# Dilated attention: unscaled weights, sums joined in the mixture, and half of the turned copies on another engine

**Profile.** How to read it: one execution, slowest core, us unless ns; L and a number is a source line. 1 busy time by engine, 2 the same in 40 slices (tenths; PEclk the granted TensorE clock), 3 DMA queues, 4 the chain that set the end, 5 groups by cost and what they waited for, 6 DMA issues and landing times.

```text
span 2764.1 us, 42750 instructions
## 1 busy us (share of the span) xinstructions
PE 2720.5 (98%) x15918; PEld 2275.9 (82%) x15918; DVE 1216.5 (44%) x2066; ACT 1263.1 (46%) x1929; POOL 1169.0 (42%) x470
## 2 busy tenths in 40 slices
PE   7999999999999999999999999999999999999999
PEld 6876888888888776888888889998887688889987
DVE  6276114555123564125553067770315511467731
ACT  5366335555245465345554244442426543544442
POOL 3313553444444215553444544445332245454553
PEclk9999999999999999999999999999999999999999
DMA  6200333332334101342333332323431123323332
GB/s 181 88 13 13 92 106 103 106 92 92 106 111 124 39 13 47 92 135 84 96 91 107 111 95 92 106 95 103 133 101 47 50 65 98 122 92 98 100 107 84
DMA packets 331000, 250.77 MB, mean 91 GB/s; under 512 B 36774, under 2 KB 298614, under 8 KB 330870
## 3 DMA queue, kind: packets, MB, share of 16 engines
q1 hardware_dynamic: 328392, 247.63, 29.5%
q10 hardware_dynamic: 2478, 1.39, 0.2%
HBM read 246.52 MB, written 2.70 MB: 90 GB/s over the span
## 4 chain that ended last, share of the span: by engine, by line
PE 87%; DVE 4%; ACT 3%; issue 2%; DVEq 2%; POOL 1%; SPq 1%; ACTq 0%; DMA 0%; POOLq 0%
PE pair L2058 67%; PE pair L2481 9%; PE pair L2295 2%; PE pair L2333 1%; PE pair L2179 1%; PE pair L2351 1%; DVE wlo L1724 1%; PE pair L2402 1%; PE pair L2419 1%; PE pair L2366 1%; PE pair L2168 1%; POOL wlo L603 0%; DVE x L1352 0%; POOL wlo L619 0%; ACT whi L1058 0%
## 5 line engine op out<-in xcount | busy, mean ns | idle before, releaser
L596 POOL TENSOR_TENSOR wlo<-raw,whi 128x2048 fp32r<-128x2048 f32 x163 | 759.3, 4658 | 967.7 <-ACT whi L712 946.9
L2058 PE MATMUL pair<-hh,whi 128*128 128x512 f32 x1600 | 628.4, 393 | 1.0 <-POOL wlo L603 1.0
L2058 PE MATMUL pair<-hl,whi 128*128 128x512 f32 x1600 | 624.4, 390 | 0.0
L2058 PE MATMUL pair<-hh,wlo 128*128 128x512 f32 x1600 | 623.9, 390 | 0.0
L712 ACT ACTIVATE whi<-raw 128x2048 fp32r<-128x2048 f32 x167 | 319.7, 1915 | 436.3 <-PE pair L2058 425.2
L2058 PEld LDWEIGHTS pair<-hh,whi 128*128 128x128 f32 x1600 | 301.2, 188 | 70.0 <-issue 4.8
L2058 PEld LDWEIGHTS pair<-hh,wlo 128*128 128x128 f32 x1600 | 301.2, 188 | 63.2
L2058 PEld LDWEIGHTS pair<-hl,whi 128*128 128x128 f32 x1600 | 301.2, 188 | 61.0
L603 POOL TENSOR_TENSOR wlo<-raw,whi 128x256 fp32r<-128x256 f32 x128 | 101.2, 827 | 264.9 <-ACT whi L712 144.9
L2481 PE MATMUL pair<-hh,whi 128*128 128x256 f32 x576 | 166.3, 289 | 2.5 <-DVE tmp L1752 2.2
L2481 PE MATMUL pair<-hl,whi 128*128 128x256 f32 x576 | 162.9, 283 | 0.0
(11 more groups left out here) (408 smaller groups left out, 5494.2 us busy)
## 6 DMA issues: line engine op xcount, KB each, us to landing
raw<-in_w_in SPq DMA_DIRECT2D x118, 512.0 KB, 4.0
raw<-in_w_up SPq DMA_DIRECT2D x88, 512.0 KB, 4.5
raw<-in_ffn_w_gate SPq DMA_DIRECT2D x44, 512.0 KB, 4.0
raw<-in_ffn_w_up SPq DMA_DIRECT2D x44, 512.0 KB, 4.6
raw<-in_w_down SPq DMA_DIRECT2D x40, 512.0 KB, 4.1
raw<-in_ffn_w_down SPq DMA_DIRECT2D x40, 512.0 KB, 4.1
raw<-in_w_out SPq DMA_DIRECT2D x24, 512.0 KB, 4.2
raw<-in_w_proj_nsa SPq DMA_DIRECT2D x16, 256.0 KB, 4.0
```

The source lines that it names most:

```text
L596: pool.tensor_tensor(wlo[:, s, :], raw[:, s, :], whi[:, s, :].bitcast(f32), ALU.subtract).then_inc(lo_ready, 1)
L2058: o = pe.matmul(out, l, r, start=start and first, stop=stop and last)
```

**Starting point.**

| what | us |
|---|---|
| time, median of 3 runs (2768.31 to 2771.53) | 2771.06 |
| the profiled execution's own time | 2765.86 |
| its span | 2764.1 |
| TensorE busy | 2720.5 |
| VectorE busy | 1216.5 |
| ScalarE busy | 1263.1 |
| GpSimd busy | 1169.0 |

**Reference program.**

```python
s = s - slopes[:, None, None, None] * dist[None]
s = jnp.where(valid, s, -jnp.inf)
lse = jax.nn.logsumexp(s, axis=-1)
p = jnp.exp(s - lse[..., None]).astype(v.dtype)
o = jnp.einsum('nhbqk,nhbkd->nhbqd', p, vblk)
...
# _dilated_mixture, over the three groups g
alpha = jax.nn.softmax(jnp.stack(lses, axis=0), axis=0)
o = jnp.stack(outs, axis=0) * alpha[..., None].astype(outs[0].dtype)
return o.transpose(1, 2, 0, 3, 4).reshape(B, T, NB_WIDTH)
```

**Patch.** The weights of the dilated attention stay divided by nothing: the pass on VectorE with its reciprocals goes, and transposes follow the exponentials directly. Copies of turned weights alternate between ScalarE (even steps) and VectorE (odd steps), each with a semaphore of its own. The logarithm and its subtraction go. Instead the negated maxima and the row sums are each turned by twelve transposes and copied, in the first and the second of the projections that follow; the factors are the exponentials of the differences of the maxima, divided by the sum over the three groups of exponential times row sum. Left out below are the tiles' allocations, the names of the semaphores, and a helper that is no longer used.

```diff
@@ -1218,7 +1215,7 @@
                 act.wait_ge(S.dil_transposed, a + 1)
                 if a >= 2:
                     act.wait_ge(S.dil_pv, a - 1)
-                act.activation(bPT[:, a % 2], bank[4 + a % 2][:, :].rearrange("p (h c) -> p h c", h=2), ACT.Copy).then_inc(S.dil_copied, 1)
+                act.activation(bPT[:, 0], bank[4][:, :].rearrange("p (h c) -> p h c", h=2), ACT.Copy).then_inc(S.dil_copied, 1)
 
             def back_in_order(u):
 
...
@@ -1230,13 +1227,12 @@
             for a in range(ND):
                 if 1 <= a < ND - 1:
                     dil_exp(a + 1)
-                dil_copy(a)
+                if a % 2 == 0:
+                    dil_copy(a)
                 if 2 <= a < 6:
                     upper_quarter(DIL_UNITS[8][0] + 1, DIL_UNITS[8][1], a - 2)
                 if a - 1 in DIL_END:
                     back_in_order(DIL_END.index(a - 1))
-            act.drain()
-            act.activation(lse[:, :], bstat[:, 1, :], ACT.Ln).then_inc(S.ln_done, 1)
             back_in_order(5)
             def alpha_upper(t):
 
...
@@ -1277,16 +1273,16 @@
                     alpha_upper(1)
                 if u < 5:
                     upper(v + 1, s)
-                if u == 0:
-                    act.wait_ge(S.lseT_done, 1)
-                    for g in range(3):
-                        dil = ORDER[g]
-                        o = act.activation(lseT[:, g].rearrange("p (l r) -> p r l", r=dil),
-                                           bank[4 + g][0:4, :].rearrange("p (r l) -> p r l", r=dil), ACT.Copy)
-                    o.then_inc(S.lseT_ready, 1)
                 if u == 1:
                     act.wait_ge(S.mx_ready, 1)
                     act.activation(alp[:, :, :], alp[:, :, :], ACT.Exp).then_inc(S.aexp_done, 1)
+                if u < 2:
+                    act.wait_ge(S.statT_done, u + 1)
+                    for g in range(3):
+                        dil = ORDER[g]
+                        o = act.activation((statT, sumT)[u][:, g].rearrange("p (l r) -> p r l", r=dil),
+                                           bank[4 + g][0:4, :].rearrange("p (r l) -> p r l", r=dil), ACT.Copy)
+                    o.then_inc(S.statT_ready, 1)
                 if u == 3:
                     alpha_upper(2)
                     alpha_upper(3)
...
@@ -1887,16 +1883,12 @@
                                                      -1.0, 3e38, ALU.add, ALU.min, bstat[:, 0, col:col + 1])
                 o.then_inc(S.dil_biased, 1)
 
-            def dil_scale(a):
-
-                g, t, i, tiles = DIL[a]
-                dve.wait_ge(S.dil_exp, a + 1)
-                dve.reciprocal(dil_cols(2, g, t, tiles), dil_cols(1, g, t, tiles))
-                dve.drain()
-                pr = bP[:, a % 3].rearrange("p h (i k) -> p h i k", i=len(tiles))
-                by = dil_cols(2, g, t, tiles).rearrange("p h (i o) -> p h i o", o=1).broadcast_to([P, 2, len(tiles), WIN // len(tiles)])
-                dve.tensor_tensor(pr, pr, by, ALU.mult).then_inc(S.dil_scaled, 1)
-
+            def dil_copy(a):
+
+                dve.wait_ge(S.dil_transposed, a + 1)
+                if a >= 2:
+                    dve.wait_ge(S.dil_pv, a - 1)
+                dve.tensor_copy(bPT[:, 1], bank[5][:, :].rearrange("p (h c) -> p h c", h=2)).then_inc(S.dil_copied_dve, 1)
 
             for u in range(9):
                 g, c = DIL_KIND[u]
...
@@ -1909,9 +1901,6 @@
                     dve.wait_ge(S.dtab_set, 1)
                     dil_bias(0)
                     dil_bias(1)
-                    dve.drain()
-                    dil_scale(0)
-                    dil_scale(1)
                 tile(v, s, 1)
                 if c < 2 or g > 0:
                     to = (bqT, bkT)[c][:, g, 1] if c < 2 else bvT[:, g - 1, 1]
...
@@ -1925,13 +1914,10 @@
                     dve.wait_ge(S.bqk_act, 3)
                     dve.tensor_copy(bv0[HD:P, 4:7], bv0[0:HD, 1:4]).then_inc(S.bqk_dve, 1)
             for a in range(ND):
-                if a >= 2:
-                    dil_scale(a)
+                if a % 2:
+                    dil_copy(a)
                 if a + 2 < ND:
                     dil_bias(a + 2)
-
-            dve.wait_ge(S.ln_done, 1)
-            dve.tensor_tensor(lse[:, :], lse[:, :], bstat[:, 0, :], ALU.subtract).then_inc(S.lse_ready, 1)
 
             def alpha_lower(t):
 
...
@@ -1991,21 +1977,25 @@
                     dve.tensor_copy(to.rearrange("p (c r) -> p r c", r=8), bank[2 * s + 1][:, :].rearrange("p (r c) -> p r c", r=8)).then_inc(S.aqk_dve, 1)
                 dve.drain().then_inc(dve_read, 1)
                 if u == 0:
-                    dve.wait_ge(S.lseT_ready, 1)
-                    dve.tensor_tensor(mz[:, 0], lseT[:, 0], lseT[:, 1], ALU.max)
+                    dve.wait_ge(S.statT_ready, 1)
+                    dve.tensor_tensor(mz[:, 0], statT[:, 0], statT[:, 1], ALU.min)
                     dve.drain()
-                    dve.tensor_tensor(mz[:, 0], mz[:, 0], lseT[:, 2], ALU.max)
+                    dve.tensor_tensor(mz[:, 0], mz[:, 0], statT[:, 2], ALU.min)
                     dve.drain()
                     for g in range(3):
-                        o = dve.tensor_tensor(alp[:, g], lseT[:, g], mz[:, 0], ALU.subtract)
+                        o = dve.tensor_tensor(alp[:, g], mz[:, 0], statT[:, g], ALU.subtract)
                     o.then_inc(S.mx_ready, 1)
                 if u == 1:
                     dve.wait_ge(S.aexp_done, 1)
-                    dve.tensor_tensor(mz[:, 1], alp[:, 0], alp[:, 1], ALU.add)
+                    dve.wait_ge(S.statT_ready, 2)
+                    for g in range(3):
+                        dve.tensor_tensor(sumT[:, g], sumT[:, g], alp[:, g], ALU.mult)
                     dve.drain()
-                    dve.tensor_tensor(mz[:, 1], mz[:, 1], alp[:, 2], ALU.add)
+                    dve.tensor_tensor(sumT[:, 0], sumT[:, 0], sumT[:, 1], ALU.add)
                     dve.drain()
-                    dve.reciprocal(mz[:, 0], mz[:, 1])
+                    dve.tensor_tensor(sumT[:, 0], sumT[:, 0], sumT[:, 2], ALU.add)
+                    dve.drain()
+                    dve.reciprocal(mz[:, 0], sumT[:, 0])
                     dve.drain()
                     for g in range(3):
                         o = dve.tensor_tensor(alp[:, g], alp[:, g], mz[:, 0], ALU.mult)
...
@@ -2589,8 +2579,10 @@
             def dil_transpose(a):
 
                 if a >= 2:
-                    pe.wait_ge(S.dil_copied, a - 1)
-                pe.wait_ge(S.dil_scaled, a + 1)
+                    pe.wait_ge((S.dil_copied, S.dil_copied_dve)[a % 2], a // 2)
+                if a == 0:
+                    pe.wait_ge(S.dil_biased, 2)
+                pe.wait_ge(S.dil_exp, a + 1)
                 for hf in range(2):
                     for b in range(2):
                         at = hf * WIN + b * P
...
@@ -2605,7 +2597,7 @@
                     if u >= 2:
                         pe.wait_ge(S.ob_copied, u - 1)
                     add_zeros(6 + u % 2, True)
-                pe.wait_ge(S.dil_copied, a + 1)
+                pe.wait_ge((S.dil_copied, S.dil_copied_dve)[a % 2], a // 2 + 1)
                 for b in range(2):
                     i = i0 if g == 0 else tiles[b]
                     for hf in range(2):
...
@@ -2642,6 +2634,14 @@
                 if a >= 0:
                     dil_values(a)
 
+            def turned_stat(n):
+
+                for g in range(3):
+                    for i in range(TT):
+                        o = pe.transpose(bank[4 + g][0:4, i * P:(i + 1) * P],
+                                         bstat[:, n, 16 * g:16 * g + 16].rearrange("p (h i) -> p i h", i=TT)[:, i], ident)
+                o.then_inc(S.statT_done, 1)
+
             def grid(ap):
 
                 return ap.rearrange("p (r c) -> p r c", r=8)
...
@@ -2678,6 +2678,9 @@
             for u, (v, s) in enumerate(NA_UNITS):
                 if u > 0:
                     dense(v, s, H, KT, 256, [(2 * s, ks, 0)])
+                if u == 1:
+                    pe.wait_ge(S.statT_ready, 1)
+                    turned_stat(1)
                 if u == 3:
                     pe.wait_ge(S.const2_in, 16)
                     pe.wait_ge(S.alpha_ready, 1)
...
@@ -2702,14 +2705,8 @@
                     na_score(1)
                 dense(v, s, H, KT, 256, [(2 * s + 1, ks, P)])
                 if u == 0:
-                    pe.wait_ge(S.lse_ready, 1)
-                    pe.wait_ge(S.dil_copied, ND)
                     pe.wait_ge(S.ob_copied, 5)
-                    for g in range(3):
-                        for i in range(TT):
-                            o = pe.transpose(bank[4 + g][0:4, i * P:(i + 1) * P],
-                                             lse[:, 16 * g:16 * g + 16].rearrange("p (h i) -> p i h", i=TT)[:, i], ident)
-                    o.then_inc(S.lseT_done, 1)
+                    turned_stat(0)
                 if u == 3:
                     alpha_spread(2)
```

(14 more changed lines are left out.)

**Predicted.** TensorE was taken to bound the whole kernel, ScalarE the sixteen steps. Of 3.4 us idle, 2.2 us won minus 1.3 us of transposes gave 0.9 us faster: 2770.2 us, range 2767.4 to 2772.4.

**After the run.** Run time stayed within half a per cent, up by 0.19%.

The changed kernel takes 2775.68 us (median of 8 runs, 2772.93 to 2777.86); the kernel before, run beside it, 2769.68 us. The ratio is 1.0019 (95% interval 1.0010 to 1.0028), which is 5.3 us slower (2.8 to 7.8). The profiled execution took 2774.92 us with a span of 2773.1 us; 2.3 us of its 9.0 us over the span before lie ahead of the dilated attention, where nothing was changed, so the two traces are compared stretch by stretch.

| stretch, us | before | after | difference |
|---|---|---|---|
| first dilated score to the first of the twelve small transposes | 51.08 | 48.47 | -2.6 |
| from there to the first spreading product of the factors | 28.54 | 32.99 | +4.5 |
| from there to the first neighbourhood score | 30.80 | 35.72 | +4.9 |

A forecast was written before the change was run, and what follows sets the result against it.

The forecast's parts named there:

- ScalarE paced the sixteen steps: Dilated attention's sixteen steps: ScalarE, busy 27.77 of 29.50 us, sets the pace; TensorE is busy 26.07 us.
- about 2.2 us would come back: Sixteen steps: of TensorE's 3.4 us idle time, 2.2 us are won by taking every second copy off ScalarE.
- the second dozen of transposes would cost 1.3 us: TensorE, turning a second statistic: twelve more small transposes, 1.47 us first to last, 1.3 us counted, no idle time to hide them.
- the mixture would cause no wait: Mixture's factors: three more ScalarE copies and products, yet ready before TensorE's first spreading matmul, given a 2.9 us lead.
- the factors' former lead of 2.9 us over TensorE: Before the change: factors' last piece ended at 2140.84 us, TensorE's first spreading matmul came at 2143.72 us.
- the one long VectorE operation of the chain to shorten: Mixture's chain: one long first VectorE operation should shorten; no size given.
- The strongest way to the other side: Mixture's longer chain ends some 3 us behind TensorE's first spreading matmul; with 1.3 us of transposes, about 2773.2 us; no own chance.
- the time would stay within 0.2% of before (5.5 us) either way: Whole kernel: change within 0.2% (5.5 us), chance 0.94; faster by more 0.04, slower 0.02.

**Why the prediction was wrong.**

The main cause: three small VectorE products at the end of the mixture's chain slipped behind the start of a 4.58 us GpSimd pass, and the first of them was held up until the pass was over (4.62 us instead of 0.6 us). TensorE, which needs the factors, idled 3.1 us and then ran at the lower clock level for some 6.7 us, which cost another 3.3 us. I had forecast 0.9 us faster (2770.2 us, range 2767.4 to 2772.4); the kernel took 2775.68 us, 5.3 us slower than the kernel before (ratio 1.0019, 1.0010 to 1.0028).

Point by point:

- **That ScalarE paced the sixteen steps, and that about 2.2 us would come back, was right.** The steps gave back 2.6 us in the changed kernel, and with the steps' change alone the kernel took 2767.11 us, a ratio of 0.9988 (0.9979 to 0.9997) to the kernel before. ScalarE's relief came through as TensorE's idle time fell from 3.4 to 1.0 us in the steps.
- **That the second dozen of transposes would cost 1.3 us was right**: 1.31 us each time in the chain of waits.
- **That the mixture would cause no wait was the step that failed.** I took the factors' former lead of 2.9 us over TensorE, added the 1.3 us by which TensorE would come later, and expected the one long VectorE operation of the chain to shorten; what the added copies and products cost I did not add up. The long operation did shorten (the first operation after the exponentials fell from 3.83 us to 1.45 us), but in all the chain grew by 3.3 us: the final products began 23.7 us after the first small transpose before, and 27.0 us after. By itself that was still in time: with the reciprocal in PSUM the factors were done 0.9 us before TensorE asked. What I didn't do was to ask why that operation had been long. In the profile before, it ran beside a GpSimd pass (2129.56 to 2134.18 us) and ended 0.5 us behind it, as the held-up product does in the changed kernel; that it was held up in the same way is argued from this and was not tested by itself. The final products began at 2138.96 us and the next pass at 2140.44 us, when, at a third of their 1.88 us each, the third product had just begun. The pass came only 1.3 us later in the changed kernel and the products 3.3 us later, which put them 0.50 us behind its start. So the hold-up was not gone: it had left an operation early in the chain and came back at its end, where TensorE waits.
- **The strongest way to the other side, as I had put it, was a wait of 3 us, and its length was right (3.1 us), by luck. Its price was not**: I had put the wait down to the longer chain, which by itself would have been ready in time, and had not named the hold-up behind GpSimd. I gave it 2773.2 us, some 2 us over before, because I left out that TensorE comes back from such a wait at half the clock. The four spreading matmuls took 3.63 instead of 1.91 us and the next 24 dense ones 7.24 instead of 5.67 us, 1.7 + 1.6 = 3.3 us together.
- **That the time would stay within 0.2% of before (5.5 us) either way** held by the ratio of 1.0019, but narrowly: its interval reaches to 1.0028.

The lines of the kernel before in which the first operation is held up and the next of the same size is not (start, duration, instructions):

```profile
2129.56 4.62 POOL L596 TENSOR_TENSOR wlo<-raw,whi 128x2048 fp32r<-128x2048 f32 x1 [7.62 <-ACT whi L712]
2130.89 3.83 DVE L2004 TENSOR_TENSOR mz<-alp 4x512 f32<-4x512 f32 x1 [2.69 <-ACT alp L1289]
2134.79 0.68 DVE L2006 TENSOR_TENSOR mz<-mz,alp 4x512 f32<-4x512 f32 x1
...
2140.44 4.85 POOL L596 TENSOR_TENSOR wlo<-raw,whi 128x2048 fp32r<-128x2048 f32 x1 [6.26 <-ACT whi L712]
```

The sum by the traces is -2.6 + 1.3 + 3.1 + 3.3 = +5.1 us, and +5.3 us (2.8 to 7.8) was measured. The 1.3 us of transposes are read from the traces; the other terms were each taken away or left alone once. With the reciprocal written to PSUM, so that the final products read one operand from SBUF instead of two, the wait and the 3.3 us behind it were gone (only the short fall of 1.6 us, told of below, was left), and the kernel took 2767.77 us, 0.9988 of before (0.9978 to 0.9998; the kernel before took 2772.11 us beside these runs). With thirteen products that nothing reads put into the wait, the factors came as late but the clock stayed at 1.00 over the spreading matmuls and the 24 dense ones behind them, and the kernel took 2771.15 us (ratio 1.0001, 0.9992 to 1.0011). With the mixture's change alone it took 2775.54 us (ratio 1.0024, 1.0014 to 1.0035).

The hold-up also stands in the Trainium skill: "SBUF — State Buffer", section "Who interferes with whom", says that a VectorE instruction with two inputs in SBUF contends with a GpSimd instruction that reads SBUF, and that the order of issue decides which of the two is blocked. The traces agree: 4.62 us for the first product, begun 0.50 us after the pass, with two operands in SBUF, and 1.87 us for all three products within the pass with one in PSUM.

The fall of the clock after a wait resembles what "TensorE: Matmul & The Clock Gate" of the Trainium skill describes under "HAM oscillation — how this bites in real kernels": there, in one kernel, waits for transfers between groups of matmuls made each next group start at the lower clock. The traces show the same for this single wait of 3.1 us, which was for VectorE and not for a transfer (0.52 and 0.50 behind it, 1.00 when the wait was filled).

What stays open: what brings on the short fall of the clock that a fully busy TensorE showed between the first spreading product and the neighbourhood's scores. It was there in four kernels that had no idle wait here, the unchanged one among them (32.42 to 32.51 us), and absent from one trace of the unchanged kernel (30.80 us). Each time it lay in the 24 dense products behind the first or the second four spreading ones; whether those bring it on was not tested. Falls in other places change from run to run too: over 920 to 940 us TensorE was busy throughout in both traces of the unchanged kernel, with a mean granted clock of 1.00 in the one and 0.83 in the other. Over their whole spans, which differ by 10.3 us, the clocks are 0.998 and 0.994; that difference alone is worth some 11 us by my estimate (0.004 of 2770 us), so a single trace's span says little here.

**What to carry to other kernels.**

When a chain of small operations is lengthened or moved, look at what each operation will run beside at its new time. An operation that is long without reason of its size (here 3.83 us beside 0.68 us for the next of the same size) tells of a hold-up, and the hold-up can move with the schedule instead of going away. A wait of TensorE can cost more than its length: here 3.1 us of waiting cost 6.4 us, because the lower clock behind it cost 3.3 us more. Not every wait does: the 3.4 us of idle time scattered over the sixteen steps of the kernel before left the clock at 1.00. A cheap way out of such a contention between VectorE and GpSimd, where a PSUM bank is free, is to let one of VectorE's two operands lie there.

**What the runs showed of the hardware.**

- One operand in PSUM was enough to let three 4x512 products run in 1.87 us within a GpSimd pass that held up the first of them to 4.62 us when both operands lay in SBUF.
- The granted clock can fall for a few microseconds without any idle time of TensorE: in two profiles of the unchanged kernel the same stretch of matmuls, busy throughout, took 30.80 us at a clock of 1.00 and 32.44 us at a mean clock of 0.95.
